# Gathering the next expert pair's tokens ahead of this pair's down projection

### Which function is being tuned?

```python
logits = (xf @ w_router + b_router)
top_logit, top_idx = lax.top_k(logits, TOP_K)          # 4 of 32
gates = jax.nn.softmax(top_logit, axis=-1)
...
gu = xb @ w_gate_up[e] + b_gate_up[e]                  # xb: this expert's tokens; 1024 x 2048
gate, up = gu[:, :EXPERT_FF], gu[:, EXPERT_FF:]
gate = jnp.minimum(gate, SWIGLU_LIMIT)
up = jnp.clip(up, -SWIGLU_LIMIT, SWIGLU_LIMIT)
hid = (up + 1.0) * (gate * jax.nn.sigmoid(SWIGLU_ALPHA * gate))
out = hid @ w_down[e] + b_down[e]                      # 1024 x 1024
return (out * g[:, None])
```

### What does the change do?

A second `xsel` buffer is made at float 12288 of `work`, where the first chunk of the first pair lay. The gather of pair g+1 moves into pair g: its parts one and two stand after gate/up step 3, ahead of the down bias, its part three after the transposes of `hid`. The parts are now 2, 4 and 2 tiles, each in its own PSUM region. VectorE takes all three between making `hid` and the expert rows of the next biases. The first pair gathers its own parts two and three between its steps as before, and then those of pair 1 too. VectorE's loop is unrolled by two, for the two buffers.

```diff
--- before.py
+++ after.py
@@ -230,7 +230,7 @@
         bgu = work[:, 10240:12288]
         bdn = work[:, 16384:17408]
         wr = work[:, 17408:17664].rearrange("p (k n) -> p k n", k=KD)
-        xsel = work[:, 0:1024].rearrange("p (k j) -> p k j", k=KD)
+        xsel = [work[:, c:c + 1024].rearrange("p (k j) -> p k j", k=KD) for c in (0, 12288)]
         gate = work[:, 1024:2048]
         up = work[:, 2048:3072]
         hid = work[:, 3072:4096]
@@ -378,7 +378,8 @@
         out_ready = sem("out_ready")
 
         CONSTS = 7
-        GATHER_PARTS = (slice(0, 2), slice(2, 4), slice(4, KD))
+        GATHER_PARTS = (slice(0, 2), slice(2, 6), slice(6, KD))
+        STEP_PARTS = (1, 2, 2, 3)
         ADD_BANKS = (2, 3, 6, 7)
         ROW_LOADS = 8
         LAST = A_BLOCKS + 4 * B_TURNS
@@ -402,6 +403,10 @@
 
         BIAS_PIECES = [(raw, parts_, slice(c, c + 512)) for raw, parts_, n in
                        ((bdn, bdn_parts, D), (bgu, bgu_parts, 2 * FF)) for c in range(0, n, 512)]
+
+        def gathered(n):
+
+            return (ps[:, 4, 0:2 * P], ps[:, 5, 0:4 * P], ps[:, 4, 2 * P:4 * P])[n]
 
         block = ctx.enter_context(nc.Block())
 
@@ -1165,19 +1170,17 @@
                                        spread(posm3[:, :, ds(p * 2, 2)], 3, SLOTS), ALU.is_equal),
                      sel_ready, g + 1)
 
-            def take_gathered(tiles, n, ks):
-
-
-                dve.wait_ge(gather_ps, tiles + (n + 1))
-                dve.tensor_tensor(xsel[:, ks, :],
-                                  ps[:, 4:6, :].rearrange("p b (k j) -> p (b k) j", j=P)[:, ks, :],
-                                  spread(chan[:, R_N2 + ks.start:R_N2 + ks.stop], 2, P), ALU.mult)\
-                    .then_inc(xsel_ready, 1)
-
-            def item(i, g, p, rnd):
+            def take_gathered(g, buffer):
+
+                for n, ks in enumerate(GATHER_PARTS):
+                    dve.wait_ge(gather_ps, g * 3 + (n + 1))
+                    dve.tensor_tensor(xsel[buffer][:, ks, :],
+                                      gathered(n).rearrange("p (k j) -> p k j", j=P),
+                                      spread(chan[:, R_N2 + ks.start:R_N2 + ks.stop], 2, P), ALU.mult)\
+                        .then_inc(xsel_ready, 1)
+
+            def item(i, g, p, u, rnd):
                 moe.turn(i, ITEM_STEPS)
-                for n, ks in enumerate(GATHER_PARTS):
-                    take_gathered(i * 2 + g, n, ks)
                 build_sel(g + 1, p + 1, rnd)
 
                 slots = iota[:, ds(rnd * SLOTS, SLOTS)]
@@ -1203,6 +1206,7 @@
                     sent(dve.scalar_tensor_tensor(out=hid[:, half], in0=up[:, half], scalar=1.0,
                                                   in1=gate[:, half], op0=ALU.add, op1=ALU.mult),
                          hid_ready, i * 2 + (n + 1))
+                take_gathered(g + 1, 1 - u)
                 dve.wait_ge(hidT_ps, i * 2 + 1)
                 build_sele(g + 1, p + 1)
                 for n in range(4):
@@ -1223,13 +1227,14 @@
                     finish_routing()
                     many.append(flag_set(dve))
                 else:
-
-                    take_gathered(rnd * (PAIRS * 3 + 1) - 1, 0, GATHER_PARTS[0])
                     build_sel(g, 0, rnd)
                     dve.wait_ge(bias_made, g)
                     build_sele(g, 0)
-                with dve.Fori(0, PAIRS) as p:
-                    item(rnd * PAIRS + p, g + p, p, rnd)
+                take_gathered(g, 0)
+                with dve.Fori(0, PAIRS // 2) as t:
+                    for u in range(2):
+                        p = t * 2 + u
+                        item(rnd * PAIRS + p, g + p, p, u, rnd)
 
             many = []
             expert_pass(0, many)
@@ -1497,19 +1502,18 @@
             pe.matmul(ps[:, 6, E:2 * E], ones[:, :], mask[:, 0, :], start=False, stop=True).then_inc(pos_ps, 1)
             pe.matmul(ps[:, 7, 0:TT * E], ones[:, :], masks, start=True, stop=True).then_inc(pos_ps, 1)
 
-            def gather(g, n, tiles=None):
-
-
-
+            def gather(g, n):
 
                 if n == 0:
                     pe.wait_ge(sel_ready, g + 1)
-                elif n == 1:
-                    pe.wait_ge(xsel_ready, tiles + 1)
-                for k in range(KD)[GATHER_PARTS[n]]:
+                if n == 0 and (not isinstance(g, int) or g > 0):
+                    pe.wait_ge(xsel_ready, g * 3)
+                if n == 2:
+                    pe.wait_ge(xsel_ready, g * 3 + 1)
+                for m, k in enumerate(range(KD)[GATHER_PARTS[n]]):
                     for t in range(TT):
-                        mm = pe.matmul(ps[:, 4 + k // 4, (k % 4) * P:(k % 4) * P + P],
-                                       x2[:, t, k * P:k * P + P], sel[:, t, :], start=(t == 0), stop=(t == TT - 1))
+                        mm = pe.matmul(gathered(n)[:, m * P:m * P + P], x2[:, t, k * P:k * P + P], sel[:, t, :],
+                                       start=(t == 0), stop=(t == TT - 1))
                 mm.then_inc(gather_ps, 1)
 
             def halves(bank, lhs, w, first, last):
@@ -1519,7 +1523,7 @@
                                    start=first, stop=last, skip_group_check=True)
                     yield mm
 
-            def item(i, g, t, u, last_of=None):
+            def item(i, g, t, u, last_of=None, cold=False):
 
 
 
@@ -1542,23 +1546,24 @@
                 for step in range(4):
                     w = [s.rearrange("p (k n) -> p k n", k=2) for s in chunk_pair(step)]
 
-                    if step < 3:
-                        pe.wait_ge(xsel_ready, i * 2 + g + (step + 1))
+                    if step != 2:
+                        pe.wait_ge(xsel_ready, g * 3 + STEP_PARTS[step])
 
                     for n in range(4):
                         for kk in range(2):
                             k = 2 * step + kk
-                            for mm in halves(n, xsel[:, k, :], [v[:, kk, n * 512:n * 512 + 512] for v in w],
+                            for mm in halves(n, xsel[u][:, k, :], [v[:, kk, n * 512:n * 512 + 512] for v in w],
                                              False, k == KD - 1):
                                 if kk == 1 and n == 3:
                                     mm.then_inc(chunk_done, 1)
                         if step == 3 and n == 1:
                             mm.then_inc(gate_ps, 1)
 
-                    if step == 0:
-                        gather(g, 1, i * 2 + g)
-                    elif step == 1:
-                        gather(g, 2)
+                    if cold and step < 2:
+                        gather(g, step + 1)
+
+                gather(g + 1, 0)
+                gather(g + 1, 1)
 
                 for n in range(2):
                     pe.matmul(ps[:, 6 + n, :], sele[0:2 * E, :], bdn_parts[0:2 * E, n * 512:n * 512 + 512], start=True,
@@ -1570,6 +1575,7 @@
                         mm = pe.transpose(ps[:, n, f * P:f * P + P], hid[:, (4 * n + f) * P:(4 * n + f) * P + P],
                                           ident[:, :])
                     mm.then_inc(hidT_ps, 1)
+                gather(g + 1, 2)
                 pe.wait_ge(selg_ready, i + 1)
                 for tt in range(TT):
                     mm = pe.transpose(ps[:, 2, tt * P:tt * P + P], selg[:, tt, :], ident[:, :])
@@ -1610,7 +1616,6 @@
                               start=True, stop=True).then_inc(add_ps, 1)
 
                 bias(g + 1, (0, 1))
-                gather(g + 1, 0)
                 pe.wait_ge(add_taken, i + 1)
                 bias(g + 1, (2, 3))
 
@@ -1621,9 +1626,11 @@
                 gather(g0, 0)
                 if isinstance(rnd, int):
                     bias(g0, (1,), 1)
-                if isinstance(rnd, int):
                     for u in range(2):
-                        item(u, u, 0, u)
+                        item(u, u, 0, u, cold=(u == 0))
+                else:
+                    gather(g0, 1)
+                    gather(g0, 2)
                 with pe.Fori(1 if isinstance(rnd, int) else 0, PAIRS // 2 - 1) as t:
                     for u in range(2):
                         item(i0 + t * 2 + u, g0 + t * 2 + u, t0 + t, u)
```

### What did one profiled run look like?

The page is one execution under the profiler, slowest core; times in us unless marked ns, Lnnn a source line. Parts: engine busy times, 40 slices in busy tenths (PEclk is TensorE's granted clock), DMA queues, the critical chain, the costliest instruction groups (busy, mean ns, idle before and its releaser), DMA issues.

```text
span 1190.9 us, 13742 instructions
## 1 busy us (share of the span) xinstructions
PE 1086.2 (91%) x5463; PEld 537.4 (45%) x5463; DVE 365.1 (31%) x554; ACT 200.7 (17%) x289; POOL 118.1 (10%) x85
## 2 busy tenths in 40 slices
PE   6999989899998999999999888988898988898987
PEld 5999977543433333333333333333333333333332
DVE  4997995411212121212121212121212121212122
ACT  4537454301010100000000000000000000000001
POOL 3446565100000000000000000000000000000000
PEclk9999998899999999999999999999999999999999
DMA  9665559689999999999999999999999999999993
GB/s 266 210 216 177 177 182 401 238 303 423 412 422 413 421 413 421 413 423 413 422 413 423 414 422 413 422 413 422 414 421 414 422 414 421 415 420 415 420 415 130
DMA packets 97678, 441.47 MB, mean 371 GB/s; under 512 B 6376, under 2 KB 29036, under 8 KB 64556
## 3 DMA queue, kind: packets, MB, share of 16 engines
q1 hardware_dynamic: 94572, 436.81, 91.6%
q0 software_dynamic: 464, 3.69, 0.8%
q10 hardware_dynamic: 2608, 0.49, 0.3%
HBM read 439.90 MB, written 1.06 MB: 370 GB/s over the span
## 4 chain that ended last, share of the span: by engine, by line
PE 57%; DMA 25%; DVE 12%; issue 4%; ACT 1%; POOL 1%; SPq 0%; DVEq 0%; POOLq 0%; ACTq 0%
PE ps L1518 42%; DMA ring<-in_w_gate_up 24%; PE ps L1511 2%; PE ps L1609 2%; DVE work L1203 2%; DVE work L1201 2%; DVE wlo L885 2%; PE ps L1292 1%; PE ps L1285 1%; PE ps L1286 1%; PE ps L1570 1%; PE ps L1425 1%; PE ps L1426 1%; PE ps L1429 1%; DVE work L936 1%
## 5 line engine op out<-in xcount | busy, mean ns | idle before, releaser
L1518 PE MATMUL ps<-ring,work 128*64 128x512 f32 x3056 | 697.4, 608 | 46.5 <-DVE work L1172 21.5
L1518 PEld LDWEIGHTS ps<-ring,work 128*64 128x64 f32 x3056 | 230.8, 140 | 465.9 <-issue 441.4
L1212 DVE TENSOR_TENSOR work<-work,ps 128x512 f32<-128x512 f32 x64 | 44.0, 688 | 287.2 <-PE ps L1609 287.2
L1172 DVE TENSOR_TENSOR work<-ps,chan 128x256 f32<-128x256 f32 (+1 forms) x48 | 24.7, 514 | 299.6 <-PE ps L1511 299.6
L817 ACT ACTIVATE work<-work 128x512 f32<-128x512 f32 x32 | 20.2, 631 | 561.7 <-DVE work L1192 560.2
L547 POOL TENSOR_SCALAR small<-small 128x1 f32<-128x1 f32 x6 | 2.1, 353 | 960.7 <-ACT work L847 957.6
L1285 PE MATMUL ps<-xg_hi,whi 128*128 128x256 f32 x352 | 87.2, 286 | 0.2 <-ACT whi L671 0.2
L558 POOL TENSOR_TENSOR wlo<-work,whi 128x1024 fp32r<-128x1024 f32 x30 | 79.2, 2643 | 77.5 <-ACT whi L671 77.4
L1286 PE MATMUL ps<-xg_lo,whi 128*128 128x256 f32 x352 | 86.3, 283 | 0.0
L1511 PEld LDWEIGHTS ps<-work 128*128 128x128 f32 x520 | 62.5, 193 | 32.7 <-issue 32.7
L1511 PE MATMUL ps<-work 128*128 128x128 f32 x520 | 71.9, 287 | 0.7 <-DVE work L1164 0.7
(11 more groups left out here) (207 smaller groups left out, 626.4 us busy)
## 6 DMA issues: line engine op xcount, KB each, us to landing
ring<-in_w_gate_up SPq DMA_DIRECT2D x127, 2048.0 KB, 24.6
ring<-in_w_down SPq DMA_DIRECT2D x62, 2048.0 KB, 24.3
work<-in_w_in SPq DMA_DIRECT2D x22, 1024.0 KB, 5.3
work<-in_w_out SPq DMA_DIRECT2D x8, 1024.0 KB, 5.0
ring<-in_w_down SPq DMA_DIRECT2D x4, 1024.0 KB, 19.4
ring<-acum_scratch POOLq DMA_DIRECT2D x1, 2048.0 KB, 7.6
work<-in_w_gate_up SPq DMA_DIRECT2D x1, 2048.0 KB, 18.7
work<-in_x SPq DMA_DIRECT2D x2, 512.0 KB, 4.5
```

The costliest lines, as they stand in the source:

```text
L1172: dve.tensor_tensor(xsel[:, ks, :], ps[:, 4:6, :].rearrange("p b (k j) -> p (b k) j", j=P)[:, ks, :], spread(chan[:, R_N2 + ks.start:R_N2 ...
L1212: ins = dve.tensor_tensor(h[:, t, cols], h[:, t, cols], ps[:, ADD_BANKS[n], :], ALU.add)
L1518: mm = pe.matmul(ps[a * 64:a * 64 + 64, bank, :], lhs[:, a * 64:a * 64 + 64], w[a], start=first, stop=last, skip_group_check=True)
```

### What were the times without the change?

| | before |
|---|---|
| time, median of 3 (us) | 1190.92 (1189.78 to 1192.25) |
| span of the profiled execution (us) | 1190.9 |
| TensorE busy, share of the span | 1086.2 us, 91% |
| VectorE busy | 365.1 us, 31% |
| ScalarE busy | 200.7 us, 17% |
| DMA read from HBM | 439.90 MB, 370 GB/s over the span |
| mean granted TensorE clock | 0.972 of full |
| chain that ended last, by engine | PE 57%, DMA 25%, DVE 12%, issue 4% |
| gate/up and down products (L1518) | 697.4 us, 3056 records |
| gather matmuls (L1511) | 71.9 us, 520 records |

### Faster or slower?

Run time stayed within half a per cent, up by 0.23%.

Over 20 runs of each kernel the changed one took 1192.99 us (median, 1191.08 to 1196.29) and the kernel before 1191.22 us; the ratio is 1.0023, 95% interval 1.0013 to 1.0032, which is 2.7 us more (1.5 to 3.8). The ratio is made from all runs of both kernels and not from the two medians, which lie 1.8 us apart, inside the same interval. The two profiled executions don't show it: their spans are 1190.7 us after and 1190.9 us before. Single executions of one kernel differ by up to 6 us, so a difference of 3 us is read from the timings, and the traces are read piece by piece.

The account below looks back on a forecast made before the run. The prediction took the expert loop to be bound by its weight stream, so only the tail counted: 1190.9 us plus 3.0 us there, with the start taken as nothing, gave 1193.9 us, range 1190.6 to 1197.0.

Parts of the forecast that it names:

- The loop is bound by its weights: Expert loop: a pair's weights take about 60.2 us; TensorE's shorter pair only waits longer, and issue-time shifts move no landing.
- never free from 260 us on: Expert loop: from 260 us the DMA engines are never free, share 1.02, 418 GB/s.
- The tail grows by 3.0 us: Last gate/up step's end to down projection: 4.4 us of gathers added, about 1.4 us given back; +3.0 us.
- The start of the stream may lose 0 to 1 us: First pair: a second gather may leave the queue short for a moment, 0 to 1 us, taken as nothing.
- The sum, 1193.9 us: Whole kernel: 1190.9 + 3.0 = 1193.9 us, range 1190.6 to 1197.0; slower 0.61.
- The strongest way to a faster kernel: TensorE-paced 413 GB/s (260 to 320 us) rises to 418, six pairs give 0.7 us each; last step 7.1; 1188 us; faster 0.06.

### Why was the prediction right, and where two of its terms were off?

The main cause of the 2.7 us: in the expert loop the stream of weights sets the time (417 to 418 GB/s, and a pair every 60.2 us where TensorE waits for it), so that only what stands behind its end or ahead of its steady stretch counts, and the change lengthened both. Behind the last weights TensorE now does the three gather parts of a pair that doesn't exist, and the stretch up to the down projection went from 3.77 to 5.60 us in the traces. In the first pair the gather was cut anew: its second part grew from two tiles to four, gate/up step 1 starts 2.9 us behind step 0 instead of 1.7, and the queue of weight loads, which is dry at that time, is refilled 1.2 us later. The third part shrank in return, which spares a gap of the stream about ten microseconds later, so that the traces of the two kernels show a net 0.4 us (33.9 MB moved instead of 34.1 MB over 230 to 320 us). With the last pair's gather left out the ratio fell from 1.0023 to 1.0010, with the old cut of the gather put back to 1.0002, with both to 0.9993. So the timings show both places, and that nothing is lost between them; the traces size them at 1.8 + 0.4 = 2.2 us, inside the measured 1.5 to 3.8. Why the timings give more for the cut than the traces do is open.

- *The loop is bound by its weights, and what TensorE saves or adds between the steps moves no landing.* Right for the steady loop. The gather's waits went, TensorE's idle time ahead of the products rose from 46.5 to 83.5 us, and the pair stayed at 60.24 us. With 40 us of gather matmuls added over the 14 middle pairs the ratio was again 1.0023. It does not hold in the first pair: the DMA engines stand idle there twice between 240 and 255 us, and before the change once more, briefly, between 260 and 265 us (382 GB/s), so "never free from 260 us on" was nearly so. With the first pair's second part computed five times, 7.2 us more in that place, the kernel took 6.4 us more.
- *The tail grows by 3.0 us: 4.4 us of gathers, less 1.4 us of waits that they fill.* Right in mechanism and too large. The gather parts were taken from rows in which each stood by itself (1.16 and 2.05 us). Side by side the first two take 2.88 us for 24 records, and the third 0.90 us up to the next instruction: 3.78 us. The waits that they filled, and the overlaps, gave back 1.95 us, not 1.4. That is 1.83 us in the traces. Left out of the changed kernel, the last pair's gather brought 1.5 us by the timings, and 1.1 us with the old cut, where the interval of each kernel's ratio reaches some 1.2 us to either side; the two are compatible with 1.83.
- *The start of the stream may lose 0 to 1 us, taken as nothing, because the first pair now carries a second gather.* This is the step that failed. There is a loss, and it has another cause: the new cut of the parts, in a place where the DMA engines wait for TensorE. The kernel before with the new cut alone, and no second gather, took 1.2 us more (-0.1 to +2.4). Against the changed kernel the old cut brought 2.5 and 2.0 us (with the last pair's gather and without it). The second gather itself costs nothing that can be seen: it stands at 266 to 272 us, where the DMA share is 1.01 and 1.02. The size is less sure than the cause. The traces show 0.4 us, as a mean over three traces with the old cut and four with the new one, with an overlap between the two groups. The rest may be chance, or the low clock described below, if it falls on the last step more often in some kernels than in others; a single trace of each kernel can't tell.
- *The sum, 1193.9 us.* The two errors, 1.2 us too much in the tail and 0.4 (traces) to 2.5 us (timings) missing at the start, went opposite ways and in part cancelled. That the number came out is partly luck and no evidence for its parts.
- *The strongest way to a faster kernel: the stream lifted from 413 to 418 GB/s, and the last step back at 7.1 us.* The row was misread. TensorE's pace was not what held the stream at 413 GB/s: the kernel before already had 417 to 418 GB/s in every 60 us from 320 to 500 us, and the 413 came from the one gap of 260 to 265 us. The new cut closed it (418 GB/s in that window), which is worth 0.4 us once and not 0.7 us in each of six pairs, and the later refill ahead of it took more. The last step at 7.09 us did come in the profiled run, and so did the low clock one step earlier; it comes and goes between runs.

The clock: a step of 32 records takes 7.09 us at the full clock (granted 1.00, 2.4 GHz), and 8.78 us when part of it runs at the low level. In the changed kernel TensorE idles for up to 3 us ahead of a step, and steps at 8.78 us follow on idle times such as 2.90 us, but 7.09 us ones do as well (3.04 ahead of the step at 787.80). In the middle of the loop this costs nothing, since a step's loads take about 10 us. The Trainium skill tells, in "TensorE: Matmul & The Clock Gate", section "HAM oscillation — how this bites in real kernels", how in a kernel with short tiles the waits for DMA make the clock fall ahead of every tile. The trace agrees in that the low clock comes behind such waits, but here it comes behind some of them only. That only the last occurrence can reach the end, by 1.7 us, is argued from the loads' 10 us and was not tried by itself.

### What carries over to other kernels?

Where a stream of transfers sets the time, a change to the compute engine is priced in three places apart: between the transfers, where it is worth nothing as long as the queue stays filled; behind the last one; and ahead of the point from which the queue never runs dry again. The third is found by windows of a few microseconds over the DMA share and the bytes moved: here a delay of 7.2 us in the first pair cost 6.4 us, and 40 us added later cost nothing. A piece of work that is only moved from one gap of such a start to the next is priced over all gaps together, since a later refill can be paid back in part at the next one. Work that is moved ahead by one iteration needs a guard in the last iteration, or it is done for nothing in the one place where nothing hides it.

### What did the runs show that was not expected?

- The same gather matmuls cost less when parts stand side by side: 24 records take 2.88 us, where parts of 8 and 16 by themselves had durations of 1.16 and 2.05, 3.2 us together. The distance between starts is what a place in the order costs, and it is a little less than the duration shown (1.08 us for 8 records between 251.42 and the next product at 252.50, shown with 1.16).
- The low clock doesn't follow from the wait ahead of it alone. In the changed kernel a step with 2.90 us of idle time ahead took 8.78 us (at 1140.58) and one with 3.04 us took 7.09 us (at 787.80). With the last pair's gather left out and the old cut put back, it fell at the end on the down projection, 15.46 us instead of 13.95, with a granted clock of 0.50 in 1160 to 1162 us, which is 1.2 GHz. In the eight traces the last gate/up step took 8.78 us in four and 7.09 us in four. So the end of a single execution can shift by about 1.7 us from this alone, as much as the effect that was looked for.
